# Two-layer diffusion backbone on eight cores: part of the attention epilogue moved to GpSimd and TensorE, the second layer's modulation moved, denominators summed four steps at a time

## The chip, the cores and the metric

The kernel runs on the 8 cores of one Trainium2 chip. Each core computes one of the 8 batch elements with its own copy of the program, and the cores exchange nothing. The metric is the device time of the slowest core in microseconds (us). In the profile the engines are PE (TensorE matmul), PEld (TensorE weight load), DVE (VectorE), ACT (ScalarE), POOL (GpSimd) and SP (SyncE, which only issues DMAs here).

## The reference, cut to what matters

```
for l in range(2):                        # latent x: 2048 x 1024, context: 256 x 1024
    six modulation vectors = silu(c) @ w_ada[l] + b_ada[l]   (for c and for c_ctx)
    h = rms_norm(x) * (1 + sc1) + sh1;  q1,q2,k1,k2,v,uf,uc = split(h @ w_in[l])
    p = softmax(q1 k1^T / 8) - lam * softmax(q2 k2^T / 8)    # 4 heads, lam: a scalar
    o = rms_norm(p @ v, over the 128 of a head) * subln_g * (1 - lam_init)
    yf = fourier_mix(uf)
    yc = silu(layer_norm(depthwise_conv_31(a * sigmoid(gate)))) @ w_conv_out
    x = x + g1 * (concat(o, yf, yc) @ w_out[l])
    x = x + g2 * swiglu(rms_norm(x) * (1 + sc2) + sh2)
    # layer 0 does the same for the context, whose queries read context keys alone
return rms_norm(x, final_g)
```

## The kernel before

Everything is feature-major: 128 features on the partitions, tokens along the free dimension, in tiles of 512 tokens (TILES; the last is the context with 256). A layer has four stages: input projection with RoPE; attention; the mix stage (convolution norm, Fourier); output projection and feed-forward. The change lies in the attention stage and at the edges of the mix stage.

Attention works on tiles of 256 queries for a pair of heads and both maps. A latent tile has 18 steps, one for each block of 128 keys; a context tile (layer 0 alone, tiles 1 and 10) has 2. Layer 0 has 292 steps in 18 tiles, layer 1 has 288 in 16. A step is: TensorE makes scores for 2 heads x 2 maps (S, L656) in one of two pairs of PSUM banks; ScalarE takes Exp of 128x1024 (L1069) into one of NE = 10 buffers; TensorE multiplies V by it, two or three steps together, in two halves PVA and PVB (L676; the last PV of a layer at L694), in banks 4 and 5; and TensorE sums the denominators (SUM, L708) in bank 6, each of four column groups of the array giving one of the four rows of sums.

At the end of a tile comes its epilogue. VectorE copies the output out of banks 4 and 5 (TAKE, L1372) and takes the reciprocal of the sums (L1376). SP writes four rows of it to DRAM and reads them back to all partitions (Rall, one buffer; L1633, L1637), where the read waits for the last tile's use of Rall. VectorE multiplies (SCALE, L1324), joins the two maps as second * (-lam) + first (L1326) and squares (L1332). TensorE sums the squares over the partitions with a matrix of ones (NORM, L715); ScalarE takes Ln and Exp of 128x512 for the inverse root (ROOT, L1054, L1058); VectorE multiplies by it (LAST, L1338).

Three more kinds of work are spread over the attention steps. TAP is one of the 31 taps of the depthwise convolution on one segment, on VectorE (L1366): two latent segments of 1024 and, in layer 0, the context segment of 256, for two channel halves; 186 taps in layer 0 and 124 in layer 1. MOD is a piece of the modulation (32 small matmuls, L550), MODT its turn to columns (L559), with VectorE copying at L1197 and adding at L1211. The 20 pieces that the start leaves all lie in layer 0's attention; GpSimd issues the load of a piece's weights (1024 KB in SBUF, L1496) when the piece three before it is done. MOD, MODT and NORM share bank 7.

The order is written out by one function, att_order(l), which each engine's program walks through, taking its own events; every engine works in order and waits on semaphores. SCALE_AT, NORM_AT, ROOT_AT and LAST_AT are the steps from TAKE to each part of the epilogue, TAPS_AT and MOD_AT are positions in a tile. In the mix stage the order is that of mix_order(l): for each piece of the convolution norm MEAN (L758, L1394), a square on GpSimd (L1563), VAR (L765, L1103, L1107, L1412), with the last tile's epilogue between.

## Time and profile before

| what | value |
|---|---|
| median of 3 runs | 2323.26 us (2321.34 to 2541.77) |
| the profiled execution | span 2321.1 us on core 0; the lowest run, 2321.34 us, lies 0.2 us above it |
| the eight cores' spans | 2300.6 to 2321.1 us |
| busy: PE, DVE, ACT, POOL | 2089.6, 1298.7, 1088.4, 162.6 us |
| attention, layer 0 | about 224 to 584 us |
| attention, layer 1 | about 1415 to 1712 us |

Busy shares of the whole span mix stages with different limits; the two attention stages have to be read by themselves.

### The profile page before, as it was taken

The numbers are of one execution on the slowest core, as the hardware profiler recorded it, in microseconds if no ns is written. First come the engines' busy times: TensorE is split into PE (matmuls) and PEld (weight loads), VectorE is DVE, ScalarE is ACT, GpSimd is POOL, SyncE is SP. The second block draws the span as 40 slices with busy tenths as digits, with TensorE's granted clock in tenths as the row PEclk, the third lists the DMA queues.
The fourth block names the chain that finished last, engine by engine and source line by source line (L and its number), as shares of the span: only waits on it lengthen the run. The fifth ranks groups of instructions, "written<-read, shape, count | busy, mean of one in ns | idle before, by whom it ended". The sixth has DMA issues, their size and how long they took to land.

```text
span 2321.1 us, 41315 instructions; the slowest of 8 cores (2300.6 to 2321.1 us)
## 1 busy us (share of the span) xinstructions
PE 2089.6 (90%) x14945; PEld 971.9 (42%) x15112; DVE 1298.7 (56%) x1768; ACT 1088.4 (47%) x1396; POOL 162.6 (7%) x193
## 2 busy tenths in 40 slices
PE   1999887889899999999994999989989899999996
PEld 1345333343444545545451444333334344444442
DVE  1454777888555444434543555888874544344446
ACT  2464787889665111111112657999975611111124
POOL 2222000000100000000002331000010000000000
PEclk9999899999999999999996999999999999999998
DMA  9811734432732032020229212000037022202203
GB/s 179 146 55 19 138 76 90 93 69 62 185 120 55 1 55 38 18 42 8 34 105 201 61 45 47 29 29 29 31 109 195 13 43 55 45 11 42 42 1 145
DMA packets 50979, 160.18 MB, mean 69 GB/s; under 512 B 4312, under 2 KB 32480, under 8 KB 39776
## 3 DMA queue, kind: packets, MB, share of 16 engines
q0 software_dynamic: 37520, 73.93, 20.0%
q1 hardware_dynamic: 13264, 83.60, 10.7%
q8 instruction: 128, 2.10, 0.4%
q14 instruction: 67, 0.55, 0.1%
HBM read 213.48 MB, written 17.97 MB: 100 GB/s over the span
## 4 chain that ended last, share of the span: by engine, by line
PE 68%; ACT 15%; issue 6%; DMA 6%; DVE 4%; POOL 1%; ACTq 0%; another core or an unknown queue 0%; DVEq 0%; SPq 0%; POOLq 0%
PE ps L906 27%; PE ps L922 13%; ACT arena L1069 11%; PE ps L607 5%; PE ps L883 4%; PE ps L676 4%; PE ps L656 3%; PE ps L638 3%; DMA arena<-xT 2%; DMA arena<-rcp 2%; PE ps L619 2%; PE ps L567 1%; PE ps L708 1%; PE ps L630 1%; ACT arena L956 1%
## 5 line engine op out<-in xcount | busy, mean ns | idle before, releaser
L906 PE MATMUL ps<-arena 128*128 128x512 bf16 (+1 forms) x3107 | 653.8, 368 | 13.6 <-ACT arena L1178 10.2
L1069 ACT ACTIVATE arena<-ps 128x1024 bf16<-128x1024 f32 x580 | 555.8, 1023 | 58.4 <-PE ps L656 51.5
L1178 ACT ACTIVATE arena<-ps 128x512 f32<-128x512 f32 (+1 forms) x198 | 113.1, 573 | 795.5 <-PE ps L906 795.4
L906 PEld LDWEIGHTS ps<-arena 128*128 128x128 bf16 x3168 | 310.3, 98 | 348.9 <-issue 15.1
L1462 DVE TENSOR_TENSOR arena<-ps,arena 128x512 bf16<-128x512 f32 (+1 forms) x198 | 130.6, 661 | 499.7 <-PE ps L906 482.7
L676 PE MATMUL ps<-arena 64*128 64x512 bf16 x2296 | 344.9, 384 | 4.5 <-DVE arena L1372 2.3
L922 PE MATMUL ps<-arena 128*128 128x512 bf16 (+1 forms) x1556 | 331.5, 368 | 4.5 <-DVE arena L1478 3.0
L1478 DVE SCALAR_TENSOR_TENSOR arena<-ps,s_modT,arena 128x512 f32<-128x512 f32 (+1 forms) x432 | 297.7, 718 | 35.8 <-PE ps L922 11.3
L1366 DVE SCALAR_TENSOR_TENSOR arena<-arena,s_vT 128x1024 f32<-128x1024 bf16 (+1 forms) x300 | 317.6, 1116 | 0.0
L656 PE MATMUL ps<-arena 64*128 64x256 bf16 x2320 | 231.0, 277 | 77.5 <-ACT arena L1069 42.4
L922 PEld LDWEIGHTS ps<-arena 128*128 128x128 bf16 x1584 | 154.5, 98 | 174.3 <-issue 7.6
L656 PEld LDWEIGHTS ps<-arena 64*128 64x128 bf16 x2320 | 81.1, 95 | 198.3 <-issue 190.0
L607 PE MATMUL ps<-arena 128*128 128x512 bf16 (+1 forms) x600 | 134.3, 372 | 20.6 <-ACT arena L979 20.0
L953 ACT ACTIVATE arena<-ps 128x512 bf16<-128x512 f32 (+2 forms) x131 | 73.2, 573 | 134.2 <-PE ps L607 91.7
L1231 DVE SCALAR_TENSOR_TENSOR arena<-arena,s_gm 128x512 f32<-128x512 f32 (+1 forms) x152 | 105.4, 734 | 53.0 <-ACT arena L970 41.3
L676 PEld LDWEIGHTS ps<-arena 64*128 64x128 bf16 x2296 | 106.8, 95 | 54.1 <-issue 24.2
L883 PE MATMUL ps<-arena 128*128 128x512 bf16 (+1 forms) x568 | 118.7, 367 | 1.8 <-DVE arena L1432 1.4
L979 ACT ACTIVATE arena<-arena,s_modT 128x512 bf16<-128x512 f32 (+1 forms) x152 | 99.8, 687 | 31.5 <-DVE arena L1231 30.9
L708 PE MATMUL ps<-arena,s_cmat 128*32 128x256 bf16 x2320 | 113.9, 282 | 0.3 <-DVE arena L1376 0.3
L1527 POOL TENSOR_TENSOR arena<-arena 128x512 bf16<-128x512 f32 x64 | 81.5, 1279 | 260.2 <-DVE arena L1277 260.2
L1295 DVE TENSOR_TENSOR arena<-ps,s_ropec 128x512 f32<-128x512 f32 x64 | 44.2, 691 | 97.7 <-POOL arena L1527 71.1
L607 PEld LDWEIGHTS ps<-arena 128*128 128x128 bf16 x608 | 60.5, 100 | 86.1 <-issue 27.6
(111 smaller groups left out, 1418.3 us busy)
## 6 DMA issues: line engine op xcount, KB each, us to landing
arena<-w_ada POOLq DMA_DIRECT2D x24, 1024.0 KB, 10.9
arena<-w_ffn POOLq DMA_DIRECT2D x24, 1024.0 KB, 15.8
arena<-rcp SPq DMA_DIRECT2D x34, 512.0 KB, 4.2
...
```

The costliest lines, as they stand in the source:

```text
L607: ins = e.matmul(u.ap[:, 0:W], lhsT=w_in[:, k, ch * 128:(ch + 1) * 128], rhs=hT[:, k, 0:W], start=(k == 0), stop=(k == KD - 1))
L656: ins = e.matmul(sb[:, odd, m * 256:(m + 1) * 256], lhsT=KT[r, 2 * m + p, kb * 128:(kb + 1) * 128], rhs=QT[r, 2 * m + p, q0:q0 + 256], sta ...
L676: ins = e.matmul(ob[:, bank, :], lhsT=V[r, kb, 2 * p + bank, 0:128], rhs=E[r, bank, :], start=(ki == 0 and not second), stop=(ki == len(kb ...
L708: ins = e.matmul(u.ap[32 * g:32 * g + 32, 0:256], lhsT=ones_bf[:, 0:32], rhs=E[:, g // 2, (g % 2) * 256:(g % 2) * 256 + 256], start=(ki == ...
L883: ins = e.matmul(u.ap[:, 0:W], lhsT=w_out[:, k, m * 128:(m + 1) * 128], rhs=mixT[:, k, t0:t0 + W], start=(k == 0), stop=(k == KD - 1))
L906: ins = e.matmul(u.ap[:, 0:W], lhsT=wb[:, k, jj * 128:(jj + 1) * 128], rhs=h2T[:, k, t0:t0 + W], start=(k == 0), stop=(k == KD - 1))
L922: ins = e.matmul(u.ap[:, 0:W], lhsT=w2b[:, jj, m * 128:(m + 1) * 128], rhs=ab[:, jj, 0:W], start=(jj == 0), stop=(jj == gn - 1))
L1069: e.activation(out=Ebufs[n_s % NE], in_=ps.pair(u.bank), func=AF.Exp, scale=0.125).then_inc(u.emptied, 1)
L1178: e.activation(out=sgs[n_u % 2][:, 0:W], in_=u.ap[:, 0:W], func=AF.Silu).then_inc(u.emptied, 1)
L1366: e.scalar_tensor_tensor(out=acc, in0=z, scalar=wt, in1=acc, op0=ALU.mult, op1=ALU.add).then_inc(*d_tap.one())
L1462: e.tensor_tensor(out=ab[:, jj, 0:W], in0=g.ap[:, 0:W], in1=sgs[n_up(l, gi, i, jj) % 2][:, 0:W], op=ALU.mult).then_inc(g.emptied, 1)
L1478: e.scalar_tensor_tensor(out=XR[ti][:, m, :], in0=u.ap[:, 0:W], scalar=modT[:, l, 40 + m, col:col + 1], in1=XR[ti][:, m, :], op0=ALU.mult, ...
```

## The change

1. The context taps (62 of 256 tokens, layer 0) go from VectorE to GpSimd, each as a product (tensor_scalar) and a sum (tensor_tensor), at four positions of a tile.
2. Joining the maps and squaring go to GpSimd as two tensor_tensor (JOIN). For that -lam is multiplied into the reciprocals of the second map ahead of the DRAM trip, by one more VectorE tensor_scalar of 128x256.
3. NORM becomes four matmuls of 128 columns, one for each column group; Ln and Exp then work on 128x128; a new step ROOTB spreads the result over the partitions with four fp32 matmuls of 128 columns in bank 7, and LAST reads it from PSUM.
4. Modulation: layer 0's attention computes 12 pieces and layer 1's own attention 8, one in a latent tile at step 9 (MODT at step 13). The load of the third piece ahead is issued by GpSimd at MODT. w_out is loaded after a layer's last piece.
5. SUM is emitted for four steps at a time (six at a tile's end): 69 instead of 133 in layer 0, 65 instead of 129 in layer 1. NE goes from 10 to 12.
6. New distances for all tiles: SCALE 14, JOIN 15, NORM 19, ROOT 20, ROOTB 22, LAST 23 steps after TAKE; context tiles no longer get 6 more. All that is left of tile n-2 is emitted ahead of TAKE n.

In the order that results, a full tile of layer 0 reads (after S of each step): 2 PVB3 SUM6 TAKE NORM; 3 ROOT; 4 PVA3; 5 PVB3 ROOTB; 6 PVA2 LAST; 7 PVB2 SUM4; 9 PVB2 MOD; 11 PVB2 SUM4; 13 PVB2 MODT; 15 PVB2 SUM4 SCALE; 16 PVA2 JOIN; TAP at 0, 1, 6, 7, 8, 10, 11, 12, CTXTAP at 1, 4, 8, 13. NORM, ROOT, ROOTB and LAST are those of the tile before. In the tile after a context tile SCALE comes at 13 and again at 16, with no tap between.

```diff
-NE = 10
-SCALE_AT, NORM_AT, ROOT_AT, LAST_AT = (12, 11), (16, 15), (18, 17), (20, 19)
-CTX_LATER = 6
-TAPS_AT = ((0, 3, 4, 5, 6, 7, 8, 9, 14, 15, 16, 17), (4, 5, 6, 8, 9, 14, 15, 16))
+NE = 12
+SCALE_AT, JOIN_AT, NORM_AT, ROOT_AT, ROOTB_AT, LAST_AT = 14, 15, 19, 20, 22, 23
+SUM_STEPS = 4
+TAPS_AT = (0, 1, 6, 7, 8, 10, 11, 12)
+CTX_TAPS_AT = (1, 4, 8, 13)
-MOD_AT = ((3, 9), (5,))
+MODS = ((4, 16), (16, 24))
+MOD_AT, MODT_LATER = 9, 4
...
-            fits = (SLOT - cost - TURN_COST) // SUM_COST
-            held = open_sums[0][1] == 0 and tn and ki < 6 and open_sums[0][0] == tn
-            n = min(fits, len(open_sums), 4)
-            if n >= 2 and not held:
-                sums(n)
+            held = open_sums[0][1] == 0 and tn and ki < 7 and open_sums[0][0] == tn
+            if len(open_sums) >= SUM_STEPS and not held and cost < SLOT - TURN_COST:
+                sums(SUM_STEPS)
...
 def mix_order(l):
-        if i == 4:
-            out.append(("SCALE", tn))
+        if i == 3:
+            out.extend([("SCALE", tn), ("JOIN", tn)])
         if i == 6:
             out.extend([("NORM", tn), ("ROOT", tn)])
         if i == 7:
-            out.append(("LAST", tn))
+            out.extend([("ROOTB", tn), ("LAST", tn)])
...
@@ tensor
-                e.matmul(u.ap, lhsT=ones_bf, rhs=sqb[n_tile(l, tn) % 2], start=True, stop=True).then_inc(u.filled, 1)
+                for g in range(4):
+                    ins = e.matmul(u.ap[32 * g:32 * g + 32, 0:128], lhsT=ones_bf[:, 0:32], rhs=sqb[n_tile(l, tn) % 2][:, g * 128:(g + 1) * 128], start=True, stop=True, tile_position=(0, 32 * g))
+                ins.then_inc(u.filled, 1)
+            def root_spread(tn, bank):
+                u = ps.open(("rb", l, tn), bank)
+                w.wait_ge(ld_cself.sem, ld_cself.after(0))
+                w.wait_ge(a_rs.sem, a_rs.after(n_tile(l, tn)))
+                w.wait_ge(u.emptied, u.before)
+                for g in range(4):
+                    ins = e.matmul(u.ap[:, g * 128:(g + 1) * 128], lhsT=cself[:, g, :], rhs=rsc, start=True, stop=True)
+                ins.then_inc(u.filled, 1)
@@ scalar: Ln of u.ap[:, 0:128] to lnb, Exp of it to rsc, both 128x128 now
@@ vector: SCALE, LAST, TAKE
                 e.tensor_tensor(out=ob, in0=ob, in1=Rall, op=ALU.mult).then_inc(*d_scl.one())
-                e.scalar_tensor_tensor(out=ofs[n_t % 2], in0=ob[:, :, 256:512], scalar=neglam[:, l:l + 1], in1=ob[:, :, 0:256], op0=ALU.mult, op1=ALU.add).then_inc(*d_of.one())
...
-                e.tensor_tensor(out=sqb[n_t % 2], in0=flat, in1=flat, op=ALU.mult).then_inc(*d_sq.one())
...
+                w.wait_ge(p_of.sem, p_of.after(n_t))
+                u = ps[("rb", l, arg)]
+                w.wait_ge(u.filled, u.full)
+                e.scalar_tensor_tensor(out=mixT[:, 2 * p:2 * p + 2, q0:q0 + 256], in0=ofs[n_t % 2], scalar=gcol[:, l:l + 1], in1=u.ap.rearrange("p (a b) -> p a b", b=256), op0=ALU.mult, op1=ALU.mult).then_inc(u.emptied, 1)
...
                     e.reciprocal(out=Rcs[n_t % 2], in_=lsum.ap[:, 0:256]).then_inc(lsum.emptied, 1)
+                    w.wait_ge(lsum.emptied, lsum.after)
+                    e.tensor_scalar(out=Rcs[n_t % 2], in0=Rcs[n_t % 2], scalar1=lamcol[:, l:l + 1], scalar2=None, op0=ALU.mult).then_inc(*d_rcp.one())
@@ gpsimd
+            def join(arg):
+                w.wait_ge(d_scl.sem, d_scl.after(n_t))
...
+                e.tensor_tensor(out=of, in0=ob[:, :, 256:512], in1=ob[:, :, 0:256], op=ALU.add).then_inc(*p_of.one())
+                w.wait_ge(p_of.sem, p_of.after(n_t))
...
+                e.tensor_tensor(out=sqb[n_t % 2], in0=flat, in1=flat, op=ALU.mult).then_inc(*p_sq.one())
+            def ctx_tap(i):
...
+                    e.tensor_scalar(out=ctaps[i % 2], in0=z, scalar1=wt, scalar2=0.0, op0=ALU.mult, op1=ALU.add).then_inc(*p_prod.one())
+                    w.wait_ge(p_prod.sem, p_prod.after(i - 2))
+                    w.wait_ge(p_tap.sem, p_tap.after(i - 2))
+                    e.tensor_tensor(out=acc, in0=acc, in1=ctaps[i % 2], op=ALU.add).then_inc(*p_tap.one())
+            for i in range(MODS[l][0] + (1 if l == 0 else 0), MODS[l][0] + NWA):
+                load_wa(i)
+            for what, arg in att_order(l):
+                if what == "JOIN":
+                    join(arg)
+                elif what == "CTXTAP":
+                    ctx_tap(arg)
+                elif what == "MODT":
+                    if arg + NWA < MODS[l][1]:
+                        load_wa(arg + NWA)
+                    elif arg == MODS[l][1] - 1:
+                        load_wout()
```

## Rows read from the trace of the kernel before

**Rows 1.** Stretches: busy us of PE, PEld, DVE, ACT, POOL; granted clock; DMA share; GB/s

```profile
273.00:442.00 169.00, 135.44 (x1866) 60.28 (x1870) 128.18 (x176) 130.79 (x142) 5.28 (x10) 0.92 0.44 86
...
1415.00:1712.00 297.00, 270.25 (x3424) 111.51 (x3440) 234.14 (x211) 290.57 (x318) 2.52 (x5) 0.99 0.13 36
```

**Rows 2.** ScalarE in order of time, layer 1: start us, us, what, count

```profile
1452.97 17.37 ACT L1069 ACTIVATE arena<-ps 128x1024 bf16<-128x1024 f32 x18
...
1471.61 17.38 ACT L1069 ACTIVATE arena<-ps 128x1024 bf16<-128x1024 f32 x18
```

**Rows 3.** ScalarE in order of time, layer 0: first Exp, last ROOT

```profile
224.72 3.81 ACT L1069 ACTIVATE arena<-ps 128x1024 bf16<-128x1024 f32 x4
...
582.68 0.69 ACT L1054 ACTIVATE arena<-ps,s_epsT 128x512 f32<-128x512 f32 x1
```

**Rows 4.** Waits in 224 to 584 or 590 us: total us, times, longest

```profile
DVE arena L1324 <- DMA arena<-rcp: 34.9, 7, 8.8
...
ACT arena L1069 <- PE ps L656: 50.5, 52, 8.2
...
PE ps L656 <- DVE arena L1332: 20.7, 5, 8.0
```

**Rows 5.** Chain that ended last, 300 to 345 us: two pieces

```profile
303.22 5.15 DMA rcp<-arena
...
308.48 7.97 DMA arena<-rcp
```

**Rows 6.** GpSimd in order of time, layer 0's attention

```profile
302.08 0.53 POOL L1496 DMA_DIRECT2D arena<-w_ada  x1 [23.63 <-PE ps L550]
```

**Rows 7.** Line L1637, the broadcast of the reciprocals, in 224 to 590 us

```profile
DMA to landing us min/median/max: 3.4/6.3/10.7
```

**Rows 8.** TensorE in order of time, layer 1 (S, SUM of two, S, S)

```profile
1607.22 0.39 PE L656 MATMUL ps<-arena 64*128 64x256 bf16 x4
...
1607.98 0.40 PE L708 MATMUL ps<-arena,s_cmat 128*32 128x256 bf16 x8
1608.31 0.39 PE L656 MATMUL ps<-arena 64*128 64x256 bf16 x4
...
1608.97 0.38 PE L656 MATMUL ps<-arena 64*128 64x256 bf16 x4
```

**Rows 9.** TensorE in order of time, layer 0: SUM of four, a MOD

```profile
441.61 0.62 PE L708 MATMUL ps<-arena,s_cmat 128*32 128x256 bf16 x16
...
447.79 0.63 PE L550 MATMUL ps<-arena,s_sc_bf 128*32 128x128 bf16 x32
```

**Rows 10.** One fp32 matmul in layer 1's mix stage, and one fp32 weight load

```profile
1719.56 1.02 PE L758 MATMUL ps<-arena,s_cmatf 128*128 128x512 f32 x2
```

```profile
1720.75 0.30 PEld L765 LDWEIGHTS ps<-arena,s_cmatf 128*128 128x128 f32 x2
```

**Rows 11.** VectorE and GpSimd at the same time, layer 1's mix stage

```profile
1730.44 1.04 POOL L1563 TENSOR_TENSOR arena<-arena 128x512 f32<-128x512 f32 x1 [4.13 <-DVE arena L1394]
```

```profile
1730.76 1.27 DVE L1412 TENSOR_TENSOR arena<-arena 128x512 f32<-128x512 f32 x1
```

**Rows 12.** VectorE by line and form, 224 to 584 us: busy, mean ns

```profile
L1366 DVE SCALAR_TENSOR_TENSOR arena<-arena,s_vT 128x1024 f32<-128x1024 bf16 x120 | 149.5, 1275 | 0.0
...
L1366 DVE SCALAR_TENSOR_TENSOR arena<-arena,s_vT 128x256 f32<-128x256 bf16 x60 | 28.5, 475 | 0.0
...
L1326 DVE SCALAR_TENSOR_TENSOR arena<-arena,s_neglam 128x512 f32<-128x512 f32 x17 | 12.8, 751 | 1.8
L1332 DVE TENSOR_TENSOR arena<-arena 128x512 bf16<-128x512 f32 x17 | 11.8, 692 | 1.9 <-DVE arena L1326 0.3
```

**Rows 13.** GpSimd by line and form, whole span: busy, mean ns

```profile
L1527 POOL TENSOR_TENSOR arena<-arena 128x512 bf16<-128x512 f32 x64 | 81.5, 1279 | 260.2 <-DVE arena L1277 260.2
...
L1563 POOL TENSOR_TENSOR arena<-arena 128x256 f32<-128x256 f32 x2 | 1.2, 612 | 2.8 <-DVE arena L1394 2.8
```

**Rows 14.** Ln of 128x256 and of 128x512 in the mix stage

```profile
L1103 ACT ACTIVATE arena<-ps,s_epsT x18: 475/688/690, 590.6 to 1738.0; 128x512 f32<-128x512 f32 x16, 128x256 f32<-128x256 f32 x2
```

More of the change, by code:

```diff
@@ L138, in att_order @@
 def att_order(l):
-    out, fifo, pend, mods, turns, taps, open_sums = [], [], [], 0, [], 0, []
+    out, fifo, pend, mods, turns, taps, open_sums = [], [], [], MODS[l][0], [], 0, []
     steps, tiles = att_steps(l), att_tiles(l)
-    half, last_half, free_at = [], -9, {}
+    half, last_half, ctx_taps = [], -9, 0
     def emit(ev):
-        if ev[0] in ("MOD", "MODT", "NORM"):
-            for it in [it for it in pend if it[1][0] == "ROOT" and ("NORM", it[1][1]) in out]:
-                out.append(it[1])
-                pend.remove(it)
+        if ev[0] in ("MOD", "MODT", "NORM", "ROOTB"):
+            for opener, closer in (("NORM", "ROOT"), ("ROOTB", "LAST")):
+                for it in [it for it in pend if it[1][0] == closer and (opener, it[1][1]) in out]:
+                    out.append(it[1])
+                    pend.remove(it)
         out.append(ev)
@@ L164, in sums @@
             if tn < len(tiles) - 1:
-                late = CTX_LATER if len(tiles[tn][2]) == NCB else 0
-                pend.extend([at[l] + late, (what, tn)] for at, what in ((SCALE_AT, "SCALE"), (NORM_AT, "NORM"), (ROOT_AT, "ROOT"), (LAST_AT, "LAST")))
+                pend.extend([at, (what, tn)] for at, what in ((SCALE_AT, "SCALE"), (JOIN_AT, "JOIN"), (NORM_AT, "NORM"), (ROOT_AT, "ROOT"), (ROOTB_AT, "ROOTB"), (LAST_AT, "LAST")))
     def age():
@@ L733, in _ @@
                     att_norm(arg, 7)
+                elif what == "ROOTB":
+                    root_spread(arg, 7)
             for tn in (len(tiles) - 2, len(tiles) - 1):
@@ L864, in _ @@
                     att_norm(arg, bank8())
+                elif what == "ROOTB":
+                    root_spread(arg, bank8())
                 elif what == "FO":
@@ L1234, in _ @@
         e.memset(sc_bf[:], 0.0).then_inc(*d_eps.one())
+        e.memset(lamcol[:], 1.0).then_inc(*d_lamcol.one())
         w.wait_ge(ld_vT.sem, ld_vT.after(0))
@@ L1554, in _ @@
             items = CONV[l]
             w.wait_ge(t_sum.sem, t_sum.after(sum_no[l * ATT_STEPS0 + ATT_S[l] - 1]))
-            for i in range(len(items)):
-                W = TILES[items[i][0]][1]
-                m = ps[("cm", l, i)]
-                w.wait_ge(m.emptied, m.after)
-                if i >= 3:
-                    v = ps[("cvar", l, i - 3)]
-                    w.wait_ge(v.filled, v.full)
-                e.tensor_tensor(out=sqs[i % 3][:, 0:W], in0=cen(l, i), in1=cen(l, i), op=ALU.mult).then_inc(*p_convsq.one())
+            for what, arg in mix_order(l):
+                if what == "JOIN":
+                    join(arg)
+                elif what == "MEAN":
+                    W = TILES[items[arg][0]][1]
+                    m = ps[("cm", l, arg)]
+                    w.wait_ge(m.emptied, m.after)
+                    if arg >= 3:
+                        v = ps[("cvar", l, arg - 3)]
+                        w.wait_ge(v.filled, v.full)
+                    e.tensor_tensor(out=sqs[arg % 3][:, 0:W], in0=cen(l, arg), in1=cen(l, arg), op=ALU.mult).then_inc(*p_convsq.one())
@@ L1597, in _ @@
         e.dma_start(out=ropes[:], in_=ropes_d).then_inc(*ld_ropes.one())
+        e.dma_start(out=cself[:], in_=cself_d).then_inc(*ld_cself.one())
         for l in range(DEPTH):
```

123 lines of the change are left out of this document (80 added, 43 removed).

## The prediction

> **What bounds the kernel now.** I read the busy shares by stretch first, because the change lies in the two attention stages and the span's averages mix five kinds of work. Then ScalarE in order of time, to see whether a stage runs at the rate of its Exps; then the waits, then the chain of waits of a bad piece of layer 0.
>
> Layer 1's attention is bound by ScalarE, and cleanly: one tile's Exps start 18.64 us after the last tile's, 17.37 of that is 18 Exps back to back, and the rest is the ROOT of Ln and Exp at 128x512 [rows 2]. 18 Exps at a pitch of 0.96 make 17.28, so ROOT costs 1.36. ScalarE is busy 290.57 of 297 us, PE 270.25, DVE 234.14 [rows 1]. The reader should see that only two things can shorten this stage: a shorter ROOT, or fewer Exps.
>
> Layer 0's attention has the same Exps and doesn't reach that rate. It runs from the first Exp at 224.7 to the end of the last at 582.7, 358.0 us [rows 3]. At ScalarE's pace it would be 292 x 0.96 + 16 x 1.36 = 302. The missing 56 us are ScalarE waiting for scores: 50.5 us [rows 4]. From 273 to 442 us, 142 ScalarE instructions (126 Exps, which is seven tiles, and 16 of ROOT) take 169 us, 24.1 a tile, at a granted clock of 0.92 against 0.99 in layer 1 [rows 1]. Why scores are late there: VectorE waits 34.9 us, in 7 places, for the broadcast of the reciprocals, up to 8.8 us; and TensorE, in order, waits 20.7 us at NORM for the square that VectorE makes after it [rows 4]. In the chain the small write takes 5.15 us and the broadcast 7.97 [rows 5]; a load of modulation weights was issued 1.1 us ahead of the write [rows 6]. The broadcast's landing spreads from 3.4 to 10.7 us [rows 7]. So the loads delay it, SCALE comes late, TensorE stands, and part of the clock goes with it.
>
> **The change, part by part.** *Modulation moved and thinned.* Layer 0 gets one load a tile instead of 1.5, issued once the MOD of step 9 is done, about 10.4 us into a tile. TAKE is at step 2: copy, reciprocal and lambda end near 5.2, the write and the read go out there, and with an undisturbed 3.4 us [rows 7] the read lands near 10.5. A 1 MB load of some 11 us from 10.4 is over 3 to 4 us into the next tile. The two no longer meet in the plain tiles, and SCALE comes at 14 steps after TAKE, not 12. I take all of the excess of the seven tiles but what the new epilogue costs (below): 24.1 to about 18.7 is 38 us. The bound below is nothing gained where the traffic meets anyway, at a context tile. Layer 1 receives 8 pieces. A MOD adds about 0.6 us to a TensorE slot [rows 9], with a MODT about 1 us in 8 of its tiles. Three loads start at once; the first MOD, at step 9, may wait 0 to 3 us once. w_out comes a hundred us and more before its use: nothing.
>
> *ROOT at 128x128.* Ln falls from 688 to 475 ns between 512 and 256 columns [rows 14], 0.21 for 256, so at 128 both functions together are 0.64 shorter: 1.36 becomes about 0.72. 17 + 15 roots: 11 and 9.6 us of ScalarE, on the path in layer 1 wherever nothing else comes last.
>
> *Sums of four.* S to S takes 0.66 with values alone and 1.09 with a SUM of two [rows 8]: 0.43, of which 0.22 is eight more matmuls (0.62 against 0.40) [rows 8, 9] and 0.21 the change of tiling. A tile loses four such changes, 0.8 us of TensorE, 13 us a layer. TensorE isn't the bound, so this only pays for the rest. But the largest slot, step 2, grows: S, PVB3, SUM6 and NORM are 1.09 + 0.21 + 0.44 + 0.1 = 1.84 from S to S. Two score buffers allow 2 x 0.96 - 0.39 = 1.53 [rows 2, 8]. ScalarE then stands 0.3 us, once a tile, 5 us a layer.
>
> *ROOTB.* The trace has no fp32 matmul of 128 columns. Two records of 512 columns are 1.02 us and two fp32 weight loads 0.30 [rows 10]. If the loads set the pace, four matmuls are 1.2 us and a change of tiling 0.2: 1.4. If loads and columns don't overlap, 4 x (0.30 + 0.22) + 0.2 = 2.3. I take 1.4, since loads are seen beside columns in these rows. The slot is then 0.87 + 1.4 = 2.3, and ROOT, two steps before, has just given TensorE 0.7 on top of 1.53: it fits within 0.1. At 2.3 us it stalls 0.9 more a tile.
>
> TensorE's sum for a tile of layer 1 with MOD: 18 x 0.66-0.68 + 2.7 of sums + 0.1 + 1.4 + 1.0 = 17.3, against 18.0 of ScalarE. Both are nearly full, so I add 0.1 of small stalls. A tile comes to 18.0 + 0.3 + 0.1 = 18.4, against 18.64: 0.25 x 16 = 4 us gained in layer 1.
>
> *Join and taps on GpSimd.* VectorE loses 0.75 + 0.69 a tile and 62 taps of 0.475 in layer 0 [rows 12], and gains about 0.3 for lambda (a quarter of the size of the 1.2 us ones, one input). GpSimd pays 1.04 for the sum [rows 11], 1.28 for the square at most [rows 13], and for a context tap 0.61 [rows 13] plus a product that no row shows: between 0.3 and 0.7, I take 0.5, so 1.1. In layer 0 that is 2.3 + 4.4 = 6.7 us a tile on an engine that was free. The trace shows what it does to VectorE: an operation with two SBUF inputs that began 0.32 us into a GpSimd tensor_tensor took 1.27 us [rows 11], where 0.69 is its plain time [rows 12]. It gets nearly nothing done until GpSimd ends. The Trainium skill says so too: "SBUF — State Buffer", section "SBUF: two separate sides", calls the shared port pair an exclusive lock that a VectorE operation with two SBUF inputs and a GpSimd operation that reads SBUF take for a whole instruction. By that rule, work moved here is only half moved. If all 6.7 us met taps, VectorE would need 15.1 + 6.7 plus 1.5 of waiting for ROOTB = 23.3 us a tile.
>
> How much of it meets? GpSimd is held by the SCALE of step 15, then runs the sum, the square and three taps in a burst. VectorE has two taps there and then TAKE and reciprocal, which read PSUM. So the sum and the tap of step 13 meet taps: 1.04 + 1.1. VectorE's tile: copy 1.15, reciprocal 1.66, lambda 0.3, LAST 0.62, 8 taps 9.7, SCALE 1.2, modulation 0.4 = 15.1; + 2.1 + 1.5 = 18.7. That is at the bound in layer 0 and 17.7 in layer 1. NORM needs the square 5.2 us after SCALE ends; a tap, sum, tap, square are 1.2 + 1.05 + 1.2 + 1.28 = 4.7. It holds by half a us. Queued behind NORM on TensorE are the next scores, so a miss goes on ScalarE's account one for one.
>
> *Context tiles.* SCALE of tile 1 (and 10) now stands three steps behind that of tile 0 (9), no tap between, and its broadcast can't be issued before that one is done. A weight load has gone out at step 9, so it lands after 8 to 10 us, not 3.4 [rows 5, 7]. LAST, two taps and TAKE of tile 2 are queued behind it on VectorE, NORM of tile 1 waits for bank 7 and the square, and TensorE stands 3 (undisturbed) to 9 us, twice. I take 8: 16 us.
>
> *Sum for layer 0.* Floor: 292 x 0.96 + 17 x 0.72 = 292.6. Step 2: 5. VectorE and GpSimd above the floor, 0.3 x 14: 4. Context tiles: 16. Start, and clock lost after the two stands: 3. Together 321, against 358: 37 gained. *Mix stage:* ROOT, ROOTB, LAST in series at the end of attention and 2.3 us of join between GpSimd's squares, against 1.4 off VectorE: 0 to 2 us lost in both layers together; 1. *Total:* -37 - 4 + 1 = -40. From the profiled 2321.3 that is 2281; the median of before is 2 us higher, so against it I say **2282**, 1.8% below. No change that can be told is within 2%, 2277 to 2370.
>
> **The rivals.** *A. The stands at the context tiles don't come, and stalls of the small kind neither.* For it: undisturbed broadcasts land in 3.4 us [rows 7]. Layer 0 comes to 302, layer 1 gains 6: -61, 2262. Against it: the load's issue at step 9 is in the code.
> *B. TensorE becomes the bound.* ROOTB costs 2.3, 0.9 more on 32 tiles: 29 us back, 2311. Against it: fp32 loads beside fp32 columns.
> *C. The shared port decides, and it ends slower.* Place: layer 0's attention; from the point where VectorE's tile passes 23 us, about what the seven slow tiles take today. All 6.7 us meet taps and a tap costs 1.9 on GpSimd instead of 1.1 (another 3.2): 26.5 x 16 + 16 = 440 us, +82; layer 1 at 18.9, +4; 2409. With 1.1 a tap it is 23.3 x 16 + 16 = 389: +31 + 4, 2358. For it: the rule above and rows 11. Against it: GpSimd's burst mostly falls into VectorE's PSUM reads.
> *D. It doesn't do what it says.* If loads still meet the broadcast, because GpSimd's queue holds them back behind JOIN, layer 0 keeps half its loss: -19 - 4, 2300.
>
> **How the numbers follow.** Forecast, 2266 to 2297: 0.50. A: 0.20. B: 0.10. C: 0.08, half of it beyond 2370. D: 0.12. Low and high: 2258, a little under A, and 2314, just over B; that leaves out C and little else. Faster by over 2% is below 2277: A, and a quarter of the forecast's own case, 0.33. Slower by over 2%: 0.05. The rest, 0.62, is within.
>
> **What would show it.** In the profile after: VectorE's wait for the broadcast gone from plain tiles and left in two places, 4 to 9 us each, after tiles 0 and 9; granted clock near 1.0 from 273 us on; layer 1's Exps 18.3 to 18.4 us from tile to tile, with a gap of 0.3 after step 2; ROOT's two functions near 0.37 and 0.31 us; four fp32 matmuls of ROOTB in about 1.2 us; some taps of VectorE stretched to over 2 us beside GpSimd. I am wrong if NORM waits for the square in every tile (then 0.5 to 2 us a tile, both layers), if context taps on GpSimd take far more than 1.1 us, or if the seven tiles' loss was not the broadcast.

## The result and the profile after

The median of 16 runs is 2316.03 us against 2323.53 of 16 runs of the kernel before: a ratio of 0.9971, 95% interval 0.9961 to 0.9981. That is 7.5 us gained where 40 were forecast, and outside the range. Ratios here compare undisturbed runs of both kernels; lengths of a stage or tile are from one profiled execution each.

The profiled execution after took 2314.4 us, its slowest core (7) a span of 2312.6. Where the time went, from the starts of the first and last Exp of each attention stage and the first weight load of w_out:

| piece | before, core 0 | after, core 7 | difference | forecast |
|---|---|---|---|---|
| up to layer 0's attention | 224.7 | 226.0 | +1.3 | 0 |
| layer 0, attention | 358.0 | 334.1 | -23.9 | -37 |
| mix stage | 52.6 | 54.7 | +2.1 | +1 for both |
| up to layer 1's attention | 780.0 | 781.5 | +1.5 | 0 |
| layer 1, attention | 296.3 | 305.4 | +9.1 | -4 |
| mix stage | 52.2 | 52.9 | +0.7 | |
| rest | 557.3 | 558.0 | +0.7 | 0 |

The cores of before differ much in layer 0's attention, 342.7 to 359.9 us (median 353.7), and core 0 is one of the long ones; after takes 332.9 to 338.5 (median 335.3). So the typical core gained 18 us there and the slowest some 21. Layer 1 takes 305.2 to 308.8 in after (median 305.5), and 296.1 to 296.4 in before. The two terms for the attention stages are wrong; layer 1's even in sign.

First the chain that ended last, its share by engine, after:

```profile
PE 82%; ACT 6%; DVE 4%; issue 4%; DMA 3%; POOL 1%; DVEq 0%; another core or an unknown queue 0%; ACTq 0%; SPq 0%; POOLq 0%
```

Then stretches of after, with the columns of [rows 1]: six plain tiles of layer 0, and layer 1's attention.

```profile
301.80:418.40 116.60, 111.00 (x1574) 56.44 (x1572) 100.06 (x105) 106.46 (x120) 68.15 (x67) 1.00 0.42 84
...
1412.00:1710.00 298.00, 280.49 (x3732) 139.85 (x3729) 238.00 (x227) 268.64 (x306) 66.17 (x44) 1.00 0.24 55
```

In layer 1 ScalarE was busy 290.57 of 297 us and PE 270.25 [rows 1]; now it is 268.64 and PE 280.49 of 298. ScalarE did less and TensorE more, and the stage grew: ScalarE now stands more often for TensorE. In layer 0 six tiles take 116.6 us, 19.4 each, at a granted clock of 1.00; the slow ones took 24.1 at 0.92 [rows 1]. Over 273 to 442 us, which takes in a stand behind a context tile, after has 0.96.

ScalarE in order of time in layer 1, one tile of after, to set beside [rows 2]:

```profile
1590.86 1.02 ACT L1098 ACTIVATE arena<-ps 128x1024 bf16<-128x1024 f32 x1 [0.67 <-PE ps L664]
1591.78 0.36 ACT L1082 ACTIVATE arena<-ps,s_epsT 128x128 f32<-128x128 f32 x1
1592.23 0.31 ACT L1087 ACTIVATE arena<-arena 128x128 f32<-128x128 f32 x1
1592.45 1.92 ACT L1098 ACTIVATE arena<-ps 128x1024 bf16<-128x1024 f32 x2
1594.64 5.79 ACT L1098 ACTIVATE arena<-ps 128x1024 bf16<-128x1024 f32 x6 [0.27 <-PE ps L664]
1600.59 3.77 ACT L1098 ACTIVATE arena<-ps 128x1024 bf16<-128x1024 f32 x4 [0.17 <-PE ps L664]
1604.54 4.69 ACT L1098 ACTIVATE arena<-ps 128x1024 bf16<-128x1024 f32 x5 [0.17 <-PE ps L664]
```

ROOT is what was forecast, 0.36 + 0.31: the Exps before and behind it start 1.59 us apart instead of 0.92, so it costs 0.67. But the run of 18 Exps without a gap is broken in four places, 1.28 us in all. The tile is 19.04 us here and 19.3 with a modulation piece, where 18.64 was before. TensorE in the same tile, step 1 to step 5 (a slot is the time from the first score matmul of a step to that of the next):

```profile
1587.58 0.39 PE L664 MATMUL ps<-arena 64*128 64x256 bf16 x4 [0.52 <-ACT arena L1098]
...
1588.50 0.39 PE L664 MATMUL ps<-arena 64*128 64x256 bf16 x4
1588.78 0.82 PE L684 MATMUL ps<-arena 64*128 64x512 bf16 x6
1589.54 0.84 PE L716 MATMUL ps<-arena,s_cmat 128*32 128x256 bf16 x24
1590.20 0.23 PE L724 MATMUL ps<-arena,s_cmat 128*32 128x128 bf16 x4
1590.36 0.61 PE L664 MATMUL ps<-arena 64*128 64x256 bf16 x8
...
1592.03 0.39 PE L664 MATMUL ps<-arena 64*128 64x256 bf16 x4
1592.24 0.82 PE L684 MATMUL ps<-arena 64*128 64x512 bf16 x6
1593.00 1.16 PE L734 MATMUL ps<-arena,s_cself 128*128 128x128 f32 x8
1594.09 0.39 PE L664 MATMUL ps<-arena 64*128 64x256 bf16 x4
```

The heavy slot is 1588.50 to 1590.36, 1.86 us (forecast 1.84). ScalarE stands 0.67 behind it, not 0.3. The four fp32 matmuls are eight records of together 1.16 us, and their slot is 2.06 (forecast 2.3); ScalarE stands 0.27 behind it, not 0.1.

Waits of after in 224 to 560 us, and the landing of the broadcast, against [rows 4] and [rows 7]:

```profile
ACT arena L1098 <- PE ps L664: 42.4, 78, 5.2
...
DVE arena L1358 <- DMA arena<-rcp: 14.2, 3, 6.8
...
PE ps L724 <- POOL arena L1599: 7.7, 3, 5.4
PE ps L684 <- DVE arena L1400: 7.0, 3, 3.4
```

```profile
DMA to landing us min/median/max: 3.4/3.8/6.6
```

The broadcast lands after 3.8 us, not 6.3, and VectorE waits for it in three places, not seven. Yet ScalarE's wait only fell from 50.5 us to 42.4: the longest has gone from 8.2 us to 5.2, and there are 78 waits instead of 52.

### The profile page after: what moved, and what is told of

Its sections match the earlier page's. It is cut to its first block, busy times and chain, and to the rows that moved or that the text cites. A ratio compares the mean times of both kernels' runs of the same rounds, so it can differ in the third digit from the quotient of the medians.

```text
span 2312.6 us, 42397 instructions; the slowest of 8 cores (2300.8 to 2312.6 us)
## 1 busy us (share of the span) xinstructions
PE 2122.8 (92%) x15486; PEld 1025.4 (44%) x15486; DVE 1281.5 (55%) x1677; ACT 1065.6 (46%) x1396; POOL 385.0 (17%) x383
## 3 DMA queue, kind: packets, MB, share of 16 engines
q1 hardware_dynamic: 13408, 83.86, 10.8%
## 4 chain that ended last, share of the span: by engine, by line
PE 82%; ACT 6%; DVE 4%; issue 4%; DMA 3%; POOL 1%; DVEq 0%; another core or an unknown queue 0%; ACTq 0%; SPq 0%; POOLq 0%
PE ps L934 27%; PE ps L950 14%; PE ps L684 10%; PE ps L664 6%; PE ps L615 5%; PE ps L911 4%; PE ps L716 3%; PE ps L646 3%; DMA arena<-xT 2%; ACT arena L1098 2%; PE ps L627 2%; PE ps L734 1%; PE ps L575 1%; PE ps L638 1%; ACT arena L984 1%
## 5 line engine op out<-in xcount | busy, mean ns | idle before, releaser
L934 PEld LDWEIGHTS ps<-arena 128*128 128x128 bf16 x3168 | 310.9, 98 | 350.7 <-issue 18.2
L1394 DVE SCALAR_TENSOR_TENSOR arena<-arena,s_vT 128x1024 f32<-128x1024 bf16 x240 | 327.1, 1416 | 0.1
L1513 DVE SCALAR_TENSOR_TENSOR arena<-ps,s_modT,arena 128x512 f32<-128x512 f32 (+1 forms) x432 | 297.9, 718 | 35.7 <-PE ps L950 11.5
L664 PE MATMUL ps<-arena 64*128 64x256 bf16 x2320 | 224.5, 274 | 36.0 <-ACT arena L1098 21.7
L664 PEld LDWEIGHTS ps<-arena 64*128 64x128 bf16 x2320 | 91.5, 95 | 184.4 <-issue 157.9
L1665 POOL DMA_DIRECT2D arena<-w_ffn x12 | 8.0, 666 | 912.2 <-PE ps L950 680.1
L684 PEld LDWEIGHTS ps<-arena 64*128 64x128 bf16 x2296 | 105.2, 94 | 70.9 <-issue 50.2
L1593 POOL TENSOR_TENSOR arena<-arena 128x512 f32<-128x512 f32 x34 | 65.8, 1935 | 253.2 <-DVE arena L1358 240.3
```

Source lines behind the costliest of these rows:

```text
L664: ins = e.matmul(sb[:, odd, m * 256:(m + 1) * 256], lhsT=KT[r, 2 * m + p, kb * 128:(kb + 1) * 128], rhs=QT[r, 2 * m + p, q0:q0 + 256], sta ...
L684: ins = e.matmul(ob[:, bank, :], lhsT=V[r, kb, 2 * p + bank, 0:128], rhs=E[r, bank, :], start=(ki == 0 and not second), stop=(ki == len(kb ...
L934: ins = e.matmul(u.ap[:, 0:W], lhsT=wb[:, k, jj * 128:(jj + 1) * 128], rhs=h2T[:, k, t0:t0 + W], start=(k == 0), stop=(k == KD - 1))
L1394: e.scalar_tensor_tensor(out=acc, in0=z, scalar=wt, in1=acc, op0=ALU.mult, op1=ALU.add).then_inc(*d_tap.one())
L1513: e.scalar_tensor_tensor(out=XR[ti][:, m, :], in0=u.ap[:, 0:W], scalar=modT[:, l, 40 + m, col:col + 1], in1=XR[ti][:, m, :], op0=ALU.mult, ...
```

## The experiments

Each table entry is the length of the attention stage in us, from the start of its first Exp to the end of its last, the median of the eight cores of the profiled execution.

| kernel | layer 0 | layer 1 | ratio to before, 95% |
|---|---|---|---|
| before | 354 | 296.3 | |
| after | 335 | 305.5 | 0.9971 (0.9961 to 0.9981) |
| e1 after, sums of two | 335 | 302.8 | 0.998 (0.9927 to 1.0034) |
| e2 before, sums of four | 353 | 297.3 | none |
| e3 before, modulation moved | 320 | 302.5 | 0.986 (0.9821 to 0.9899) |
| e4 after, context tile's epilogue later | 341 | 305.6 | 1.0006 (0.9973 to 1.0039) |
| e5 after, no context taps | 331 | 306.0 | 0.9968 (0.995 to 0.9986) |
| e6 after, join on VectorE | 343 | 306.4 | 1.0017 (0.9981 to 1.0052) |
| e7 after, spread in bf16 | 331 | 300.6 | 0.9918 (0.9897 to 0.9939) |
| e8 e3 with pieces at step 10 | 320 | 303.0 | 0.9862 (0.9835 to 0.9889) |
| e9 e3 and compact root, bf16 | 309 | 291.0 | 0.9757 (0.9733 to 0.978) |
| e10 e3 and compact root, fp32 | 315 | 298.4 | 0.9811 (0.9792 to 0.9831) |
| e11 e6 with shorter distances | 338 | 299.5 | 0.9933 (0.991 to 0.9956) |
| e12 e9 and sums of four | 307 | 289.2 | 0.9743 (0.9724 to 0.9762) |
| e13 after, two Rall | 329 | 304.1 | 0.9945 (0.9923 to 0.9966) |
| e14 e13, no taps between the TAKEs | 321 | 304.2 | 0.9909 (0.9888 to 0.993) |
| e15 e12, two Rall | 307 | 289.1 | 0.9773 (0.9755 to 0.979) |
| e16 e15, no taps between the TAKEs | 306 | 289.3 | 0.9768 (0.9749 to 0.9787) |

**e3, the modulation alone.** To before:

```diff
-MOD_AT = ((3, 9), (5,))
+MODS = ((4, 16), (16, 24))
+MOD_AT, MODT_LATER = 9, 4
```

with the event rules and the loads that belong to it; GpSimd's load of a piece still waits for the piece three before.

> The kernel before with the modulation pieces placed as in the change (one a tile at step 9, 12 in layer 0, 8 in layer 1) as the only edit. If layer 0's loss was the weight loads meeting the broadcast of the reciprocals: layer 0's attention from 358 to about 312 us, layer 1 up by 4 to 9 us (its MOD slots become 1.7 us long), in all -35 to -42. If it was the number of MOD slots or the clock by itself: -10 to -18.

Layer 0 went to 320, not 312, layer 1 to 302.5 as expected, the median to 2293.8, some 32 us less than before and not 35 to 42. The collision of the weight loads with the broadcast was real, but smaller than the prediction's 38 us: the seven tiles of [rows 1] took 167.9 us in before and 138.5 in e3 (core 0 of both), 29 us, and 23 by the medians of the cores. In these 29 us there are also fewer pieces (layer 0 has 12 and not 20, at 0.76 us each in layer 1) and a clock that rose with it (0.94 over layer 0's attention in before, 0.99 in e3). No run moved the loads alone, so their own share is not shown. The broadcast's landing in e3:

```profile
DMA to landing us min/median/max: 3.3/3.7/8.5
```

So this one part gains 32 us, and the rest of the change gives some 22 to 26 of them back (by the medians, and by the ratios). ScalarE in a tile of layer 1 with a piece, in e3:

```profile
1474.49 0.68 ACT L1055 ACTIVATE arena<-ps,s_epsT 128x512 f32<-128x512 f32 x1
...
1475.85 8.63 ACT L1070 ACTIVATE arena<-ps 128x1024 bf16<-128x1024 f32 x9
1484.90 3.79 ACT L1070 ACTIVATE arena<-ps 128x1024 bf16<-128x1024 f32 x4 [0.42 <-PE ps L657]
1488.94 5.05 ACT L1070 ACTIVATE arena<-ps 128x1024 bf16<-128x1024 f32 x5 [0.25 <-PE ps L657]
```

The gaps of 0.42 and 0.25 stand behind MOD and MODT. The tile is 19.40 (to the next ROOT, at 1493.89) against 18.64: 0.76 us in 8 tiles is the 6.2 us that layer 1 lost. The piece was not covered by TensorE's slack.

**e8, the same pieces in slots without a SUM.** `MOD_AT, MODT_LATER = 10, 4`.

> The kernel before with the 8 modulation pieces of layer 1 and the thinned loads, as measured already (layer 1 302.5 us, layer 0 320), but each piece at step 10 and its turn at step 14, whose slots have no SUM. Slot theory: the 0.75 us that a piece costs a tile comes from sharing a slot with a SUM of two; without it the slot is about 1.5 us, what ScalarE allows: layer 1 comes to 297 to 299, the whole 3 to 6 us under the version with step 9. Total theory: TensorE has no slack left in these tiles and the place does not matter: layer 1 stays within 301.5 to 303.

The slot theory falls: layer 1 is at 303.0. Between these two places it doesn't matter where a piece stands.

**e1 and e2, the sums.** e1 puts the old rule for SUM into after, e2 the new rule into before:

```diff
-            fits = (SLOT - cost - TURN_COST) // SUM_COST
-            held = open_sums[0][1] == 0 and tn and ki < 6 and open_sums[0][0] == tn
-            n = min(fits, len(open_sums), 4)
-            if n >= 2 and not held:
-                sums(n)
+            held = open_sums[0][1] == 0 and tn and ki < 7 and open_sums[0][0] == tn
+            if len(open_sums) >= SUM_STEPS and not held and cost < SLOT - TURN_COST:
+                sums(SUM_STEPS)
```

> The changed kernel with denominators summed two steps at a time again (old rule), all else kept. Theory 1 (a slot's length decides): TensorE may take only about 1.10 us from one step's scores to the next, since an Exp ends 1.02 us after its start, scores start 0.22 us later and reach ScalarE 0.54 us after that; a slot of values with SUM of two is 1.09, with SUM of four 1.31, so each SUM of four stalls ScalarE by about 0.18. Then layer 1's tiles without a MOD fall from 19.04 to about 18.5, those with one stay near 19.2, and the kernel gains 8 to 14 us. Theory 2 (TensorE's total work is the bound): 13 us more TensorE work in each layer makes it 15 to 25 us slower. Theory 3 (the SBUF port shared by VectorE and GpSimd): no change.

> The kernel before with sums of four as the only edit (10 buffers kept). Theory 1: three SUM-of-four slots of 1.31 us in each tile of layer 1 stall ScalarE 0.18 each: tiles 18.64 to about 19.2, layer 1 +8 us, layer 0 +2 to +6, in all +10 to +14. Theory 2: TensorE has 0.8 us less a tile and nothing gets slower: 0 to -5. Theory 3: no change.

(T1 is the theory of single slots, T2 that of TensorE's total work, T3 that of the shared port.) None of the three holds in both kernels. In e1, layer 1's tiles without a piece fell from 19.0 to 18.6 us, about as T1 had it (18.5): ScalarE's gap behind step 2 is 0.43 there, not 0.67, and the two of 0.17 are gone. But tiles with a piece stayed at 19.3, and layer 1 gained 2.7 us in all, where T1 had 8 to 14 for the kernel. In e2 T1 fails: a SUM of four takes a slot of 1.31 us in both kernels, yet before's tiles go to 18.7 and not 19.2, and layer 1 to 297.3. T2 missed in e1 by 15 us or more. e1's interval can't tell its whole time from after's.

**e7, the spread in bf16.** `cself` and `rsc` as bf16.

> The kernel after with the compact root and its spreading matrix in bf16, so that ROOTB is four bf16 matmuls of 128 columns and not fp32 (the inverse root is rounded to bf16). TensorE theory: ROOTB's slot shrinks from 2.06 to about 1.1 us, the 0.27 us that ScalarE stands behind it goes in each tile, and TensorE gets 0.9 us of slack a tile, which in part covers the stall behind step 2: layer 1 goes from 305.5 to 298 to 301, layer 0 from 336 to about 331, the whole to about 2305. Rival (ROOTB's width is covered, the place of NORM at the heavy step 2 is all): layer 1 stays above 303.5, the whole at 2312 or more.

Layer 1 lost 4.9 us of length, the whole ratio is 0.9918: as the TensorE theory had it. ScalarE in a layer 1 tile of e7:

```profile
1584.95 1.02 ACT L1098 ACTIVATE arena<-ps 128x1024 bf16<-128x1024 f32 x1 [0.68 <-PE ps L664]
...
1586.54 7.64 ACT L1098 ACTIVATE arena<-ps 128x1024 bf16<-128x1024 f32 x8
```

The gap of 0.27 behind ROOTB is gone, that of 0.67 behind step 2 stands (0.68 here): the two are separate losses.

**e6 and e11, the place of NORM and ROOT.** e6 issues the two tensor_tensor of the join on VectorE behind SCALE; e11 adds

```diff
-SCALE_AT, JOIN_AT, NORM_AT, ROOT_AT, ROOTB_AT, LAST_AT = 14, 15, 19, 20, 22, 23
+SCALE_AT, JOIN_AT, NORM_AT, ROOT_AT, ROOTB_AT, LAST_AT = 12, 13, 16, 18, 20, 21
+CTX_LATER = 6
```

> The kernel after with the two tensor_tensor of the join (sum and square) issued by VectorE right behind SCALE; the context taps stay on GpSimd. Port theory: a join on VectorE takes 1.04 + 0.69 us more of VectorE but no longer stretches two taps by a us each, and the square is ready 1.5 us earlier: layer 0 loses 3 to 8 us, layer 1 stays within 1 us of 305.5. Rival (GpSimd's help is worth its 1.4 us a tile): layer 0 gains 10 us or more in length, since VectorE has 16.7 us of work a tile and its stretched taps remain.

> The kernel after with the join on VectorE, as measured already (layer 0 342, layer 1 305.8 us), and the distances near the old ones: SCALE 12, JOIN 13, NORM 16, ROOT 18, ROOTB 20, LAST 21, context tiles 6 later. NORM then stands at step 17 and ROOT at step 1, ahead of the heavy slot of step 2, not behind it; ROOTB is at step 3. Place theory: the stall of 0.67 us behind step 2 shrinks by 0.3 or more a tile, layer 1 comes to 299 to 302; the epilogue of tile 0 ends before TAKE of tile 2, so the two tiles behind each context tile lose some 10 us less, and layer 0 comes to 325 to 331. Rival: fp32 spreading and sums of six in one slot are what costs, wherever NORM is; layer 1 stays at 304 to 306.

e6: layer 1 as expected, but layer 0 some 7 us longer, where the port theory had it shorter and the rival 10 us or more longer. Plain tiles stay at 19.3 us; the 7 us lie in four others, and TensorE waits 12 times for TAKE (14.4 us on core 7) where it did 3 times (7.0) in after. e11 against e6: layer 1 from 306.4 to 299.5, as the place theory says, but layer 0 only from 343 to 338, not to 325 to 331. ScalarE in layer 1 of e11, from ROOT's second function on:

```profile
1588.34 0.31 ACT L1089 ACTIVATE arena<-arena 128x128 f32<-128x128 f32 x1
1588.56 1.99 ACT L1100 ACTIVATE arena<-ps 128x1024 bf16<-128x1024 f32 x2
1590.94 1.94 ACT L1100 ACTIVATE arena<-ps 128x1024 bf16<-128x1024 f32 x2 [0.39 <-PE ps L666]
```

ROOT follows the Exp of step 1, so the two Exps behind it are those of steps 2 and 3. Between them no gap is left: that of 0.67 behind the heavy step 2 is gone, as TensorE gets ROOT's time just before it. The 0.39 comes one step later, behind ROOTB, which stands at step 3 here; it was 0.27 at step 5. e11 moves all the distances together and takes NORM out of step 2 as well, so ROOT's place alone is not shown. But e1 took eight matmuls (0.22 us) out of the same slot and the gap shrank by 0.24, so NORM's four matmuls of some 0.2 us can't be the greater part of 0.67.

**e9, e10, e12, put together from e3.** e9 is e3 with NORM, ROOT and ROOTB of the change in bf16, the rest of the epilogue on VectorE at the old distances, ROOTB at step 3:

```diff
-SCALE_AT, NORM_AT, ROOT_AT, LAST_AT = (12, 11), (16, 15), (18, 17), (20, 19)
+SCALE_AT, NORM_AT, ROOT_AT, ROOTB_AT, LAST_AT = (12, 11), (16, 15), (18, 17), (20, 20), (21, 21)
```

> The kernel before with the modulation moved (measured: layer 0 320, layer 1 302.5 us) and, besides, the compact NORM and ROOT, with the spreading matrix and the root in bf16; join, square and context taps stay on VectorE, sums of two, the old distances, ROOTB at step 3, which has no values, and LAST at 4. Place theory (ROOT's 0.69 us counts in full where ROOT stands ahead of the heavy step 2 and ROOTB behind it in a light slot): a layer 1 tile goes from 18.64 to 18.0 to 18.1 and with a piece from 19.4 to 18.8, layer 1 comes to 292 to 295, layer 0 to 309 to 313, the whole to about 2275. Rival (TensorE has no slack in these tiles, so a shorter ROOT only makes ScalarE wait): layer 1 stays above 299 and the whole above 2287.

> The same with root and spreading matrix in fp32, as the change has them. ROOTB is then 1.1 us of TensorE where bf16 takes some 0.3. Place theory: it costs about 0.3 us a tile more, layer 1 at 297 to 300, the whole 8 to 12 us over the bf16 version and near the version without a compact root (2294). Rival (a light slot takes it in): layer 1 within 1.5 us of the bf16 version.

> The bf16 version above with sums of four (six at a tile's end) instead of sums of two, NE still 10. If TensorE's total is what a tile with a modulation piece waits for, 0.8 us less tiling change a tile makes these tiles 0.4 to 0.7 us shorter: layer 1 3 to 5 us below the version with sums of two. If single slots decide (1.31 us for S, values of two and SUM of four against an allowance of about 1.1), each SUM of four costs 0.17: a tile without a piece is 0.3 to 0.5 longer, layer 1 3 to 6 us above.

e9 came out better than expected: layer 1 at 291.0 where 292 to 295 was, the median at 2268.79. ROOT's saving now counts in full: 302.5 to 291.0 is 11.5 us over 16 tiles, 0.72 each. ScalarE in layer 1 of e9:

```profile
1559.68 11.62 ACT L1092 ACTIVATE arena<-ps 128x1024 bf16<-128x1024 f32 x12
1571.20 0.36 ACT L1076 ACTIVATE arena<-ps,s_epsT 128x128 f32<-128x128 f32 x1
1571.65 0.31 ACT L1081 ACTIVATE arena<-arena 128x128 bf16<-128x128 f32 x1
1571.87 10.54 ACT L1092 ACTIVATE arena<-ps 128x1024 bf16<-128x1024 f32 x11
```

No gap that the rows split off: the tile is 17.8 us. In fp32 (e10) ROOTB costs 7.4 us in layer 1 and 6.4 in layer 0, even in a slot that has no values, and the whole 13 us:

```profile
1565.04 1.16 PE L731 MATMUL ps<-arena,s_cself 128*128 128x128 f32 x8
```

```profile
1566.68 14.60 ACT L1092 ACTIVATE arena<-ps 128x1024 bf16<-128x1024 f32 x15 [0.28 <-PE ps L661]
```

Nearly the 0.27 of after. e12: sums of four make tiles with a piece 18.2 us and not 18.5, and leave the others at 17.9; layer 1 gains 1.8 us, in the direction of the total theory and about half its size. In e9 such a tile has e3's gaps of 0.42 behind MOD and 0.25 behind MODT; in e12 there are 0.19 behind the SUM of four at step 7 and 0.20 behind MOD:

```profile
1464.22 1.94 ACT L1091 ACTIVATE arena<-ps 128x1024 bf16<-128x1024 f32 x2 [0.19 <-PE ps L660]
1466.36 8.80 ACT L1091 ACTIVATE arena<-ps 128x1024 bf16<-128x1024 f32 x9 [0.20 <-PE ps L660]
```

The median is 2266.01; the interval overlaps with e9's.

**e4, e5, e13 to e16, the context tiles.** The four tiles behind the two context tiles take 24.2, 28.8, 24.6 and 22.5 us on core 0 of after, 22.9 more than four plain ones of 19.3. e4 sets the context tile's epilogue 6 steps later; e5 leaves out 60 of the 62 context taps, so that most of the context's convolution isn't computed; e13 has two buffers Rall, used in turn, and NE = 10 for the room; e14 adds

```diff
-        if ki in TAPS_AT and taps < len(taps_dve(l)):
+        if ki in TAPS_AT and taps < len(taps_dve(l)) and not (tn and len(tiles[tn - 1][2]) == NCB and ki < 4):
```

> The changed kernel with a context tile's epilogue 6 steps later again. If the stands of 3 to 6 us after tiles 1 and 10 come from SCALE of the context tile three steps behind that of its neighbour: gone, -8 to -12 us. If they come from the handling of bank 7 or the square on GpSimd alone: 0 to -3.

> The kernel after with 60 of the 62 context taps left out, so GpSimd keeps only the join and the square of each tile in the attention of layer 0 (the context part of the convolution is then not computed). Port theory: the taps on GpSimd stretch VectorE's taps and hold back the square, and make the 16 us that layer 0 has more than the kernel before with its modulation moved (336 against 320): layer 0 comes to 318 to 324 us, the whole to about 2302. TensorE theory: what layer 0 loses is lost to the order of the epilogue and the context tiles, whose stands stay: layer 0 stays within 332 to 336. Layer 1 has no context taps and stays at 305.5 in both.

> The kernel after with two buffers for the broadcast reciprocals and not one (NE 10 and not 12 makes the room), so the broadcast of a context tile is issued as soon as its reciprocals are written and needn't wait until SCALE of the tile before has read Rall. Prediction's own theory of the context tiles: the four tiles behind the context tiles, 23.2, 28.4, 24.5 and 22.5 us long against 19.3 of a plain one, lose the 6.7 us broadcast from their chain: together 8 to 14 us shorter, layer 0 at 322 to 328. Rival: what stands there is the row of copies and taps on VectorE (TAKE, two taps, TAKE) and the epilogue that is emitted late ahead of TAKE; then less than 4 us go.

> The same, and besides no tap on VectorE in the first four steps of the tile behind a context tile, so that TAKE of the context tile comes right behind TAKE of the tile before it. In the trace of the kernel after TensorE waits 3.4 us there for the copy of banks 4 and 5, since two taps of 1024 stand between. Expected: 2 to 3 us less for each of the two context tiles, 4 to 6 us against the version before it. Rival: the taps are only done later and hold something else: 0 to 1.

VectorE in after behind the first context tile: two taps, the second TAKE (L1400) and the two SCALEs (L1358):

```profile
250.62 2.48 DVE L1394 SCALAR_TENSOR_TENSOR arena<-arena,s_vT 128x1024 f32<-128x1024 bf16 x2
253.01 1.22 DVE L1400 COPY arena<-ps 128x1024 f32<-128x1024 f32 x1
...
265.87 1.21 DVE L1358 TENSOR_TENSOR arena<-arena 128x1024 f32<-128x1024 f32 x1
...
273.97 1.22 DVE L1358 TENSOR_TENSOR arena<-arena 128x1024 f32<-128x1024 f32 x1 [6.75 <-DMA arena<-rcp]
```

and TensorE at the second TAKE:

```profile
254.37 0.82 PE L684 MATMUL ps<-arena 64*128 64x512 bf16 x6 [3.39 <-DVE arena L1400]
```

Both stands are to be seen: 6.75 us for a broadcast that could not start before SCALE at 265.87 had read Rall, and 3.39 us of TensorE behind two taps. On core 0 the excess of the four tiles is 22.9 us in after, 17.0 with two buffers, 8.7 without the taps as well, and 7.2 in e3. In e13 the waits read

```profile
DVE arena L1358 <- DMA arena<-rcp: 3.9, 1, 3.9
PE ps L724 <- POOL arena L1599: 2.4, 3, 1.2
```

in place of 14.2 and 7.7. e13 gained less than expected: 5.9 us in the four tiles, not 8 to 14, between its theory and the rival's 4; layer 0 came to 329. e14 gained more, 8.3 us in these tiles and 7.3 in the layer, where 4 to 6 were expected, so the row of taps and copies on VectorE weighs more than the broadcast. e14's whole ratio is 0.9909. In e5 layer 0 came to 331, just under the 332 to 336 of the TensorE theory and far from the port theory's 318 to 324. On core 0, 4.7 of its 6.5 us are in the same four tiles (18.2 of excess), and plain ones stay at 19.3: GpSimd's taps delay the square there. Its whole ratio, 0.9968, can't be told from after's. e4 made things worse, not 8 to 12 us better: layer 0 is 5 us longer, all of it in these tiles. The waits for the broadcast fall to one of 4.1 us, but LAST now waits up to 5.0 us for ROOTB at the next TAKE.

> The best version so far (before, modulation moved, compact root with a bf16 spread, sums of four; 2266 us) with two buffers for the broadcast. Its tiles behind the context tiles take 20.2, 21.9, 19.7 and 21.5 us against 18.2. If the broadcast is what stands there, 3 to 6 us go and the whole comes to 2261; if not, it stays.

> The same without a tap in the first four steps of the tile behind a context tile. TensorE waits 1.2 us for the copy there now: 1 to 2 us less at the most.

Neither made the good kernel faster: its four tiles exceed plain ones by 10.8 us on core 0 in e12, and in e15 the medians of the cores are the same within 0.1 us for each of them. In e16 the four lose 1.5 us together, as expected, which the whole time doesn't show. What stands there in e12 is not settled.

## Why the prediction was wrong

ROOT's size, the length of the heavy slot and the place of the stands came as forecast. The collision of loads and broadcast was there too, but at most 29 us of the 38 forecast came in its seven tiles; the clock came back to 1.00 in plain tiles alone. What failed are the steps that say how much TensorE can take beside ScalarE. That the time, 2316, lies near rival B's 2311 is chance: B's cause has less than half its size.

1. *"Both are nearly full, so I add 0.1 of small stalls."* This is the step that failed first. A piece costs 0.76 us of a tile (e3), 6.2 us in layer 1, at step 9 or 10 (e8). Under it lies a reading that failed too, that ScalarE bounds layer 1 "cleanly". The first four of the 18 Exps of [rows 2], and TensorE at the same place of a later tile of before, right behind ROOT:

```profile
1471.61 3.75 ACT L1069 ACTIVATE arena<-ps 128x1024 bf16<-128x1024 f32 x4
```

```profile
1603.26 0.39 PE L656 MATMUL ps<-arena 64*128 64x256 bf16 x4 [0.68 <-ACT arena L1069]
```

With 1.02 us for one Exp, these four start 0.91 us apart, while TensorE stands waiting for ScalarE; all eighteen start 0.96 apart. So 0.96 was not ScalarE's own pace: by these rows, 17 times 0.05, some 0.9 us of a tile (an estimate) was already ScalarE waiting for TensorE, in gaps too short to be split off. TensorE had no such slack to give as the forecast drew on.
2. *Step 2's slot, allowed 1.53, stall 0.3.* The slot was sized right (1.86 for 1.84), its allowance wrong. S of step 1 had waited 0.52 us for ScalarE (row 1587.58), so TensorE was as far ahead as two pairs of banks let it be, and S of step 2 still went out only at 1588.50; the gap of 0.67 leaves it 1.86 - 0.67 = 1.19 us, not two Exps less a score. In before ROOT stood at step 0 (layer 1) or 1 (layer 0) and gave TensorE 1.36 us just there; the change moved ROOT to step 3, behind the slot that needed it. I counted that ROOT helps the slot behind it, and didn't count which slot lost it. e11 shows 6.9 us in layer 1 for the old order, and no gap behind step 2; the order of NORM, ROOT and ROOTB moved together there.
3. *ROOTB: "it fits within 0.1".* The time was 1.16, below my estimate; the price was a gap of 0.28 a tile, and in all 7.4 us in layer 1 (e10 against e9). Rival B named this term, but at 0.9 a tile and 29 us in both layers (13 measured), and with the wrong condition: it doesn't need 2.3 us.
4. *Layer 0.* The price of the context tiles came near, in part by luck: 22.9 us on core 0 against my 19 (16 of stands and 3). Only a quarter of that had the cause I gave (5.9 us go with a second buffer), and 8.3 us had one I had not: two taps between the TAKEs. The other 8.7 stay in e14. The twelve other full tiles took 231.7 us on core 7, 15.7 above a floor of 18.0, where I had allowed 0.6 each, 7. These 8.7 us and 5.6 of the four tiles (26.6 of excess on that floor, against 21) are about the 13 that layer 0 misses.
5. *Sums of four* were forecast to save 0.8 us of TensorE a tile. They gain 1.8 us in layer 1 where ROOT stands ahead of the heavy slot (e12), and lose 2.7 in after (e1).
6. *The port.* Forecast 2.1 us of VectorE a tile. The 120 taps of layer 0's attention in after, against [rows 12], and GpSimd's operations over the span:

```profile
L1394 DVE SCALAR_TENSOR_TENSOR arena<-arena,s_vT 128x1024 f32<-128x1024 bf16 x120 | 166.2, 1436 | 0.1
```

```profile
L1593 POOL TENSOR_TENSOR arena<-arena 128x512 f32<-128x512 f32 x34 | 65.8, 1935 | 253.2 <-DVE arena L1358 240.3 <-DVE s_modT L1241 13.0
...
L1618 POOL TENSOR_TENSOR arena<-arena 128x256 f32<-128x256 f32 x60 | 55.2, 920 | 9.0 <-POOL arena L1615 0.4
L1615 POOL TENSOR_SCALAR arena<-arena,s_vT 128x256 f32<-128x256 bf16 x60 | 40.9, 682 | 0.4
```

16.7 us more over 16 tiles is 1.0 a tile, half my price; a context tap is 0.92 + 0.68 = 1.6 us, not 1.1. Rival C did not come: plain tiles kept their 19.3 us when the join went back to VectorE (e6) and when the context taps were left out (e5). The join on GpSimd is worth 7 us of layer 0 (e6), in four tiles.

7. *Mix stage:* +2.1 and +0.7 against +1. GpSimd's sum and square stand between the squares of the convolution norm, as said.

What single changes add up to in layer 1, if they add: 296.3, +6.2 pieces, -11.5 compact root, -1.8 sums, which is e12's 289.2; then +7.4 fp32 and +6.9 order make 303.5. The other 2.0 us of after are not assigned. In layer 0 likewise 307 + 6 (fp32) + 4 (context taps) + 14 (e14) = 331 of 335; the last two lie partly in the same tiles, so this sum is the weaker one.
